# Half products of the k, v and q0 projections moved into the opening of a decoder layer, with the x tiles turned first

### What is the reference?

```python
mod = jnp.dot(jax.nn.silu(c), w_ada) + b_ada             # conditioning, per sequence
sh1, sc1, g1, sh2, sc2, g2 = jnp.split(mod[:, None, :], 6, axis=-1)
u = layer_norm(x) * (1 + sc1) + sh1
proj = jnp.dot(u, w_in)                                  # 2048 deep
q, k, v, glu_a, glu_b, gate_a, gate_b = jnp.split(proj, SPLITS, axis=-1)
q, k = rope(q, pos), rope(k, pos)
attn = attend(q, k, v)                                   # window 128, sinks
conv = silu(layer_norm(causal_depthwise(concat([conv_prev, glu_a * sigmoid(glu_b)]), w_dw, b_dw)))
merged = sigmoid(gate_a) * (attn @ w_br_attn) + sigmoid(gate_b) * (conv @ w_br_conv)
x = layer_norm(ALPHA * x + g1 * (merged @ w_out), ln1_gain, ln1_bias)
u2 = layer_norm(x) * (1 + sc2) + sh2
h = silu(u2 @ w_ffn_gate) * (u2 @ w_ffn_up)
x = layer_norm(ALPHA * x + g2 * (h @ w_ffn_down), ln2_gain, ln2_bias)
```

### Which lines change?

The x tiles are turned two after each conditioning block, so all ten are done before block 3 of the conditioning. After the two blocks of b = 3, the first eight of the sixteen chunks are known. Then the products of chunks 0 to 7 with the k, v and q0 weights are made, and ScalarE stores them raw in float32 (`rawK`, `rawV`, `rawQ`). The weight tiles of k, v and q0 are loaded as two halves. The products of chunks 8 to 15 follow later: k before the second glu unit, v after it, q0 between the last convolution groups (`LASTQ`). VectorE adds the raw halves, with the rotary steps in `rope_sum`. x has three buffers instead of two, the convolution state is loaded later, and the rotary tables too.

```diff
@@ -30,12 +30,13 @@
 
 def start_order():
 
-    out, t = [], 0
-    for k in range(16):
-        out.append(("ada", k % 2, k // 2))
-        if k in (1, 2, 3, 5, 6, 7, 9, 10, 11, 12):
-            out.append(("T", t))
-            t += 1
+    out = []
+    for b, tiles in enumerate(((0, 1), (4, 5), (8, 9), ())):
+        out += [("ada", 0, b)] + [("T", t) for t in tiles]
+        out += [("ada", 1, b)] + [("T", t) for t in (((2, 3), (6, 7), (), ())[b])]
+    out += [("H", "k"), ("H", "v"), ("ada", 0, 4), ("H", "q"), ("ada", 1, 4)]
+    for b in range(5, 8):
+        out += [("ada", 0, b), ("ada", 1, b)]
     return out
 
 
...
@@ -49,9 +50,9 @@
 
 NG = 32
 CONV_AT = {("glu", i, c): ((4 * i - 8, 4 * i - 7, 4 * i - 6)[c],) if c < 2 else (4 * i - 6, 4 * i - 5) for i in range(2, 8) for c in range(3)}
-CONV_AT |= {("v", 2): (24,), ("v", 5): (25,), ("v", 8): (26,), ("k", 0): (27,), ("k", 1): (28,), ("q", 0): (29,), ("q", 1): (30,), ("q", 2): (31,)}
-EARLY = {("glu", 3): (2, 0), ("glu", 4): (2, 1), ("glu", 5): (2, 2), ("glu", 6): (2, 3), ("glu", 7): (2, 4), ("v",): (2, 5), ("k",): (2, 6),
-         ("q", 0): (2, 7)}
+LASTQ = [("conv", 24), ("q", 0), ("conv", 25), ("conv", 26), ("q", 1), ("conv", 27), ("q", 2)] + [("conv", g) for g in range(28, NG)]
+EARLY = {("glu", i): (2, i - 1) for i in range(1, 8)}
+EARLY[("q", 0)] = (2, 7)
 MIDDLE = [("ada", v, b) for b in range(6) for v in (3, 4)][0:11]
 BEHIND = {3: ("ada", 4, 5), 5: ("ada", 3, 6), 7: ("ada", 4, 6), 9: ("ada", 3, 7), 11: ("ada", 4, 7)}
 
...
@@ -115,9 +116,10 @@
 
 
 def ring_order():
-    out = [("ada", v, b) for kind, v, b in [x for x in start_order() if x[0] == "ada"]]
-    out = out[:14] + [("glu", 1)] + out[14:]
-    for key in [("glu", i) for i in range(2, 8)] + [("v",), ("k",), ("q", 0)]:
+    out = [("ada", *x[1:]) if x[0] == "ada" else ("half", x[1]) for x in start_order() if x[0] != "T"]
+    out.insert(out.index(("ada", 1, 3)), ("half", "k"))
+    out.pop(out.index(("half", "v")) - 1)
+    for key in [("k",), ("glu", 1), ("v",)] + [("glu", i) for i in range(2, 8)] + [("q", 0)]:
         out.append(key)
         if key in EARLY:
             out.append(("ada", *EARLY[key]))
...
@@ -366,11 +368,14 @@
         kz = place("kz", [128, 4, 2, 1152], BF16, GLU)
         kTs = place("kTs", [128, 2, 128], BF16, TM + 9216)
         raw = [place(f"raw{i}", [128, 2, 1152], F32, RAW + 9216 * i) for i in range(2)]
-        xs = [place(f"xs{i}", [128, D], F32, YO + 8192 * i) for i in range(2)]
+        xs = [place(f"xs{i}", [128, D], F32, YO + 8192 * i) for i in range(3)]
+        rawV = place("rawV", [128, 10, 256], F32, YO + 6912)
+        rawK = place("rawK", [128, 2, 1280], F32, YO + 17152)
+        rawQ = place("rawQ", [128, 2, 1152], F32, TM)
         sgt = [place(f"sgt{i}", [128, 416], F32, QO + 1664 * i) for i in range(2)]
         g0R = place("g0R", [128, 4096], BF16, QO + 6656)
         gf = [place(f"gf{i}", [128, 384], F32, QO + 3328 + 1536 * i) for i in range(2)]
-        rt = [place(f"rt{i}", [128, 512], F32, TM + 2048 * i) for i in range(4)]
+        rt = [place(f"rt{i}", [128, 512], F32, QO + 10752 + 2048 * i) for i in range(2)]
         rq = [place(f"rq{i}", [128, 384], F32, DG + 1536 * i) for i in range(4)]
         kcT = [place("kcT0", [128, 16, 128], BF16, KO), place("kcT1", [128, 16, 128], BF16, DG + 2048)]
         vcb = place("vcb", [128, 16, 4, 65], BF16, GLU)
...
@@ -417,12 +422,14 @@
                     src = wa[key[1] * 8 + key[2]]
                 elif kind == "glu":
                     src = w1[key[1]]
+                elif kind == "half":
+                    src = w1[{"k": 8, "v": 9, "q": 10}[key[1]]][:, 0:2048]
                 elif kind == "k":
-                    src = w1[8]
+                    src = w1[8][:, 2048:4096]
                 elif kind == "v":
-                    src = w1[9]
+                    src = w1[9][:, 2048:4096]
                 elif kind == "q":
-                    src = w1[10 + key[1]]
+                    src = w1[10 + key[1]] if key[1] > 0 else w1[10][:, 2048:4096]
                 elif kind == "gate":
                     src = wgt[key[1]]
                 elif kind == "brw":
...
@@ -435,11 +442,10 @@
                     src = w5[key[1] * 8 + key[2] * 2 + key[3]]
                 else:
                     src = w5[16 + key[1]]
-                ring_in[n % NRING].up(e.dma_start(out=ring[n % NRING][:], in_=src), n)
+                dst = ring[n % NRING][:, 0:2048] if kind in ("half", "k", "v") or key == ("q", 0) else ring[n % NRING][:]
+                ring_in[n % NRING].up(e.dma_start(out=dst, in_=src), n)
 
             ident_in.up(e.dma_start(out=identb[:], in_=identd), "ident")
-            wt_in.up(e.dma_start(out=wt[:], in_=wdwd.rearrange("p (g w) -> p g w", w=36)))
-            wt_in.up(e.dma_start(out=ids[:], in_=idsd), "all")
             for key in ORDER:
                 if key == ("wo", 6):
                     pool.wait_ge(pe_done, ("gate", 15))
@@ -449,13 +455,15 @@
                     pool.wait_ge(pe_done, ("S", 31))
                     cache_in.up(e.dma_start(out=vcb[:], in_=vcd.rearrange("p (s g c) -> p s g c", g=4, c=65)), "all")
                 load(*key)
-                if key == ("ada", 0, 5):
+                if key == ("half", "q"):
                     g0_in.up(e.dma_start(out=g0R[:], in_=w1[0]), "all")
-                if key == ("ada", 1, 6):
+                    wt_in.up(e.dma_start(out=wt[:], in_=wdwd.rearrange("p (g w) -> p g w", w=36)))
+                    wt_in.up(e.dma_start(out=ids[:], in_=idsd), "all")
+                if key == ("glu", 2):
                     state_in.up(e.dma_start(out=XP[:, :, 0:128], in_=stTd), "all")
                 if key == ("q", 0):
                     mask_in.up(e.dma_start(out=mk[:], in_=maskd.rearrange("p (k c) -> p k c", c=256)), "pair")
-                if key == ("k",):
+                if key == ("q", 1):
                     pool.wait_ge(pe_done, ("conv", 21))
                     pool_done.up(e.memset(kz[:].rearrange("p h a c -> p (h a c)").bitcast(F32), 0.0), "kz")
                 if key == ("q", 2):
...
@@ -488,15 +496,16 @@
             c_in.up(e.dma_start(out=craw[:], in_=cT), "all")
             b_in.up(e.dma_start(out=bT[:], in_=badaT.rearrange("p (v c) -> p v c", v=6)), "all")
             for t in range(10):
-                if t >= 2:
-                    sp.wait_ge(act_done, ("z", t - 2))
-                    sp.wait_ge(xs_in[t % 2], t - 2)
-                xs_in[t % 2].up(e.dma_start(out=xs[t % 2][:], in_=xin[t]), t)
-                if t == 1:
+                if t >= 3:
+                    sp.wait_ge(act_done, ("z", t - 3))
+                    sp.wait_ge(xs_in[t % 3], t - 3)
+                xs_in[t % 3].up(e.dma_start(out=xs[t % 3][:], in_=xin[t]), t)
+                if t == 9:
                     const_in.up(e.dma_start(out=flg[:], in_=flagd))
                     const_in.up(e.dma_start(out=onesq[:], in_=onesd))
                     const_in.up(e.dma_start(out=cvT[:], in_=cvd.rearrange("p (i w) -> p i w", w=3)))
                     const_in.up(e.dma_start(out=sink[:], in_=sinkd.rearrange("p (i w) -> p i w", w=4)), "all")
+            sp.wait_ge(pe_done, ("vh", 9))
             rope_in.up(e.dma_start(out=identf[:], in_=identd))
             rope_in.up(e.dma_start(out=rcos[:], in_=ropec))
             rope_in.up(e.dma_start(out=rsin[:], in_=ropes), "all")
...
@@ -686,7 +695,25 @@
                     if kcs[-1] == 15:
                         pe_done.up(ins, u)
 
-            done, tiles = [0, 0], 0
+            def first_half(name):
+
+                rv = slot("half", name)[:, 0:2048].rearrange("p (k c) -> p k c", c=256)
+                if name == "v":
+                    for t in range(10):
+                        u = ("vh", t)
+                        p = ps[take(u, (2, 3, 4, 5, 6, 7))]
+                        pe.wait_ge(dve_done, ("u", 0 if t < 7 else 1, 7))
+                        group(p[:, 0:256], [(uT[:, kc, t * 128:(t + 1) * 128], rv[:, kc, :]) for kc in range(8)], u)
+                else:
+                    for c, (lo, hi) in enumerate(KCH if name == "k" else CH):
+                        for w in range(2):
+                            u = (name + "h", c, w)
+                            p = ps[take(u, (2, 3, 4, 5, 6, 7))]
+                            pe.wait_ge(dve_done, ("u", c // 2, 7))
+                            group(p[:, 0:hi - lo], [(rv[:, kc, w * 128:(w + 1) * 128], uT[:, kc, lo:hi]) for kc in range(8)], u)
+                release("half", name)
+
+            done = [0, 0]
 
             def glu0_to(k, g):
 
...
@@ -697,13 +724,13 @@
             for item in start_order():
                 if item[0] == "ada":
                     ada_cols(item[1], item[2], (0, 1))
-                    if item[1] == 0 and item[2] >= 6:
-                        glu0_to(item[2], 0)
-                        if tiles == 10:
-                            glu0_to(item[2], 1)
```

(153 more changed lines are left out.)

### What did one profiled run look like?

The page is one execution under the profiler, slowest core; times in us unless marked ns, Lnnn a source line. Parts: engine busy times, 40 slices in busy tenths (PEclk is TensorE's granted clock), DMA queues, the critical chain, the costliest instruction groups (busy, mean ns, idle before and its releaser), DMA issues.

```text
span 2131.5 us, 33819 instructions; the slowest of 8 cores (2120.2 to 2131.5 us)
## 1 busy us (share of the span) xinstructions
PE 1962.4 (92%) x14020; PEld 1168.3 (55%) x14020; DVE 784.4 (37%) x1437; ACT 441.3 (21%) x815; POOL 96.8 (5%) x175
## 2 busy tenths in 40 slices
PE   1239899999899999999999999999999999999997
PEld 1225567777556666654456666445666644566543
DVE  2353456788503222149831111342111133211188
ACT  2211122466560111105640001000000000010022
POOL 1100001000000000000000000000000000000000
PEclk9989999999999999999999999999999999999999
DMA  9995575668384585594367986333483333543522
GB/s 196 218 188 103 111 142 112 116 107 135 65 178 78 96 151 95 86 186 169 119 137 124 193 174 148 60 69 71 89 152 73 67 60 65 94 79 60 99 99 119
DMA packets 51559, 249.45 MB, mean 117 GB/s; under 512 B 10472, under 2 KB 20328, under 8 KB 23920
## 3 DMA queue, kind: packets, MB, share of 16 engines
q0 software_dynamic: 28448, 171.51, 47.7%
q1 hardware_dynamic: 22960, 75.77, 11.4%
HBM read 392.60 MB, written 30.88 MB: 199 GB/s over the span
## 4 chain that ended last, share of the span: by engine, by line
PE 79%; DMA 11%; DVE 6%; issue 2%; ACT 1%; POOL 0%; DVEq 0%; SPq 0%; ACTq 0%; POOLq 0%
PE quad L633 59%; PE quad L720 6%; DMA ring<-wa 5%; PE quad L941 4%; PE quad L853 3%; DMA xs<-xin 2%; PE quad L732 1%; PE quad L643 1%; DVE tW L1518 1%; PE quad L783 1%; DVE XR L1640 1%; DMA woR<-wo 1%; DMA XP<-gluD 1%; DVE tmp L1631 1%; DMA bias<-lngb 1%
## 5 line engine op out<-in xcount | busy, mean ns | idle before, releaser
L633 PE MATMUL quad<-mergedT,ring 128*128 128x384 bf16 x4224 | 688.9, 326 | 1.6 <-ACT tA L1208 1.6
L633 PEld LDWEIGHTS quad<-mergedT,ring 128*128 128x128 bf16 x4224 | 412.4, 98 | 274.7 <-issue 2.8
L633 PE MATMUL quad<-ring,hT 128*128 128x512 bf16 x1152 | 249.0, 379 | 0.0
L633 PE MATMUL quad<-uT,ring 128*128 128x384 bf16 x1344 | 220.4, 326 | 0.0
L633 PEld LDWEIGHTS quad<-ring,hT 128*128 128x128 bf16 x1152 | 112.7, 98 | 135.7
L633 PEld LDWEIGHTS quad<-uT,ring 128*128 128x128 bf16 x1344 | 131.4, 98 | 87.1 <-issue 0.3
L643 PE MATMUL quad<-csT,ring 128*128 128x17 bf16 x1536 | 46.6, 172 | 117.1 <-ACT uT L1034 60.0
L720 PE MATMUL quad<-uT,ring 128*128 128x384 bf16 (+2 forms) x864 | 149.3, 332 | 0.0
L1597 DVE TENSOR_TENSOR hT<-quad,tA 128x384 bf16<-128x384 f32 x66 | 36.8, 558 | 300.9 <-PE quad L633 294.2
L1597 DVE TENSOR_TENSOR hT<-quad,tB 128x384 bf16<-128x384 f32 x66 | 36.8, 557 | 300.3 <-PE quad L633 300.3
L1208 ACT ACTIVATE tA<-quad 128x384 f32<-128x384 f32 x66 | 32.5, 492 | 552.9 <-PE quad L633 552.9
(11 more groups left out here) (205 smaller groups left out, 1942.9 us busy)
## 6 DMA issues: line engine op xcount, KB each, us to landing
ring<-w POOLq DMA_DIRECT2D x75, 1024.0 KB, 10.5
ring<-wa POOLq DMA_DIRECT2D x48, 1024.0 KB, 18.1
ring<-wgt POOLq DMA_DIRECT2D x16, 1024.0 KB, 13.9
xs<-xin SPq DMA_DIRECT2D x10, 1024.0 KB, 14.6
XS<-xin SPq DMA_DIRECT2D x9, 1024.0 KB, 5.0
x1D<-XS SPq DMA_DIRECT2D x9, 1024.0 KB, 3.9
XR<-x1D SPq DMA_DIRECT2D x9, 1024.0 KB, 7.8
ring<-wbr POOLq DMA_DIRECT2D x8, 1024.0 KB, 10.2
```

The lines of the kernel that those rows point to most:

```text
L633: ins = e.matmul(out, lhsT=lhsT, rhs=rhs, start=(i == 0), stop=(i == len(pairs) - 1))
```

### What were the times without the change?

| | |
|---|---|
| median, lowest, highest of 3 runs | 2141.75, 2135.55, 2404.67 us |
| profiled execution: time, span | 2133.07 us, 2131.5 us (core 5) |
| TensorE, VectorE, ScalarE busy | 92%, 37%, 21% of the span |
| 0 to 160 us: TensorE busy | 39.6 us |
| 100 to 120, 120 to 140, 140 to 160 us: moved by DMA | 212, 197, 162 GB/s |
| 160 to 180, 180 to 200, 220 to 240 us: granted clock | 0.84, 1.00, 0.83 |
| 240 to 400 us: TensorE busy | 159.98 us |
| the same, VectorE busy | 91.66 us |

### Faster or slower?

About level: a run takes 0.49% more time than it did.

| | before | changed |
|---|---|---|
| median, lowest, highest | 2140.4, 2135.55, 2404.67 us (5 runs) | 2150.74, 2144.94, 2428.85 us (5 runs) |
| ratio, 95% interval | | 1.0049 [1.0034, 1.0064] |
| profiled execution: time, span | 2133.07, 2131.5 us | 2150.74, 2149.2 us |
| 80 to 140 us: share of DMA busy, GB/s | 1.04, 209 | 0.57, 96 |
| first glu unit ends (core 5) | 174.4 us | 195.2 us |

What follows compares the result with a forecast made beforehand. DMA was taken to bound the opening until about 160 us, TensorE the stretch from 174 to 391 us. Savings of 25 + 6 + 7 less 13 and 2 made 23 us: from 2141.75 to about 2117 us, range 2098 to 2132 us.

Steps and rivals of the forecast that it cites:

- half products leave the TensorE-bound stretch: 174 to 391 us: half of k (8.9 us), q0 (8.0 us) and ten v tiles (about 9 us) move out, saving some 25 us.
- the opening ends earlier: Opening, DMA-bound until about 160 us: half tiles replace the second glu tile and the convolution state leaves, saving 6 us.
- the wait for the second glu unit's way through DRAM vanishes: Around the second glu unit: k and v halves give its trip through DRAM time to end, saving 7 us.
- waits in the last convolutions: Last convolutions: VectorE has 31 us of work against some 18 us of TensorE work, so TensorE waits about 13 us.
- handover at the start of k: Start of k: the halves' own handover costs perhaps 2 us.
- its other side: Opening: k and v halves hold two of four ring slots, last conditioning weights land 25 us later; time about 2150 us.

### Why was the prediction wrong?

The forecast was a gain of 23 us, to 2117 us, with 2098 to 2132 us as its range; the kernel became 0.49% slower, 2150.74 us, a ratio of 1.0049 [1.0034, 1.0064].

**The main cause.** All weights pass through a ring of four slots, which are refilled, in order, only when TensorE releases them. In the kernel before, ten x tiles and the conditioning blocks alternate, so that a slot comes free every 9 us or so (ten times between 23.8 and 109.3 us). In the changed kernel TensorE turns the x tiles for 84 us (19.5 to 103.5 us) with only four conditioning blocks between them, one every 19 us, and then makes 28.5 us of half products (11.67 + 8.90 + 7.96), while slots are held or stand full. The loads behind a blocked one in the same queue wait too. DMA sets the pace of the opening. In the kernel before it was full until 160 us; in the changed one it stood idle for 25.6 of the 60 us from 80 to 140, and the conditioning weights came 19.6 us later (the last block at 189.2 instead of 169.6 us). With the three half tiles in buffers of their own, at the same places in the queue, DMA idled 6.4 us of the 60, the first glu unit ended at 176.3 instead of 195.2 us, and the kernel took 0.9954 of the time before instead of 1.0049.

**Step by step**, on core 5, up to the first attention scores:

| term | forecast | measured |
|---|---|---|
| half products leave the TensorE-bound stretch | -25 us | -25.4 us, by the times of the moved matmuls |
| the opening ends earlier | -6 us | +20.8 us |
| the wait for the second glu unit's way through DRAM vanishes | -7 us | -9.2 us |
| waits in the last convolutions | +13 us | +28.3 us |
| handover at the start of k | +2 us | none |
| sum | -23 us | +14.5 us |

- *Half of k, v and q0, 25 us, leaves the stretch that TensorE bounds.* Right. All of k and v and half of q0 left the stretch behind the last glu unit (17.8 + 18 + 8 = 43.8 us), and 18.4 us of them, the second halves of k and v, came into the stretch ahead of it.
- *The opening ends 6 us earlier, since it moves nearly the same bytes.* This is the step that failed most, by 27 us. The bytes were right: 33.7 MB before and 33.6 MB after, up to the end of the first glu unit. DMA's busy time there even fell, from 0.99 x 174.4 = 172.7 us to 0.86 x 195.2 = 167.9 us. But the bytes were taken to flow without a pause. That needs a free slot at all times, and the slots hang on TensorE's order of work. The prediction named a ring that stands still as its other side (the last conditioning weights 25 us later) and gave it too little weight. The time that it gave for this side, about 2150 us, is what was measured, but its own terms don't add up to it: 25 us later there, 25 us of waits in the last convolutions and 2 us of handover, less 25 and 7 us, make 20 us more than 2141.75, some 2162 us. That the figure matches is luck.
- *The changed order of x tiles costs nothing.* This was taken for granted without a term, and it was wrong: with that order and the third x buffer alone in the kernel before, the first glu unit ended 12.5 us later and the ratio was 1.0043 [1.0027, 1.0059]. It cannot be added to the other number: the changed kernel carries this hole and the half tiles' hole in one stretch of idle DMA, and how the 20.8 us divide between the two was not isolated.
- *The k and v products around the second glu unit cover its way through DRAM.* Right. From the end of the first glu unit to the conditioning block behind the last it took 154.4 us before and 165.2 us after, and in the latter TensorE is busy without a gap. Less 18.4 us for the second halves of k and v and 1.6 us for two conditioning blocks, both now made there, that is 145.2 us, or 9.2 us less. The hole itself was 7.5 us; the rest goes with the granted clock, which behind the hole was down to 0.83 of full speed (220 to 240 us of the kernel before).
- *In the last convolutions VectorE has 31 us of work and TensorE waits 13 us.* This is the other step that failed, by 15 us. VectorE's work was sized right: with one wait moved away it was busy 31.35 of 32 us. What TensorE loses by it was not, and a wait was left out. From that conditioning block to the scores it took 62.7 us before and 45.6 us after; by work alone it should have been 62.7 - 17.8 (k) - 18 (v) - 8 (half of q0) - 1.6 (two conditioning blocks) = 17.3 us. Of the missing 28.3 us, 10.7 us is VectorE's wait for the last store of the glu results, which the change put in front of the diagonal builds. The forecast knew that the last glu result takes 12.8 us to reach DRAM, and gave it no time in the sum. Moving only that wait behind the first q0 chunk brought the stretch to 34.9 us and took the ratio from 1.0049 to 1.0015 [1.0003, 1.0026]. The other 17.6 us, against 13, are what VectorE's own work costs, with TensorE's clock in it: the stalls took that to 0.80 of full speed even with the wait moved (362 to 394 us), and how much of the 17.6 us this makes was not isolated.

With both faults mended, the half tiles outside the ring and the wait moved, two runs took 2118.72 and 2119.29 us beside 2135.75 us before. So the idea is worth some 17 us on this kernel, and the way it was built cost 27 us. The profiled pair differs by 17.7 us at the end, 3 us more than at the scores, while the ratio stands for 10.5 us. The pair is an extreme one: the profiled run of the changed kernel was the slowest of three (2150.74, 2149.56, 2144.94 us), and that of the kernel before, at 2133.07 us, was faster than the 2135.55 us that its other runs took at best. Where those last 3 us of the pair come from was not isolated.

### What carries over to other kernels?

Work put into a DMA-bound stretch is free only if DMA keeps running during it: count the buffers that are free while the new work runs, in microseconds of transfer, and compare them with the length of the work (four slots of about 6 us here, against 28.5 us behind 84 us in which a slot came free every 19 us). A buffer that holds the operand of the filler work should not come out of the ring that feeds the bound; whether a deeper ring would have done as well was not run. And when code is reordered, look at each wait that stands at the head of an in-order queue: what stands behind it now, and has its event happened by then? That goes for the queues that issue transfers too: here a load that needed no slot stood behind one that waited 17.77 us for its own.

### What did the runs show of the hardware?

**A megabyte written with a cast costs DMA twice a plain one.** The DMA queues of the kernel before from 20 to 160 us (packets, MB written, share of 16 engines):

```profile
q0 software_dynamic: 6499, 18.41, 81.3%
q1 hardware_dynamic: 1911, 9.84, 22.8%
```

The weights (q0) are read as float32 and written as bfloat16; the x tiles (q1) are float32 on both sides. That is 0.813 x 140 / 18.41 = 6.2 us of all 16 engines for a written MB of the first and 0.228 x 140 / 9.84 = 3.2 us of the second. Counted by the bytes that are read the two are alike, 3.1 and 3.2 us, since a float32 tile is twice its bfloat16 copy. The first queue also carried the convolution state in short packets, so 6.2 us is a mean. It goes with this that the changed kernel moved 252 GB/s with x tiles in the mix (60 to 80 us) and 169 GB/s with weights alone (160 to 200 us), both at a full share. Time in such an opening is to be counted by the share of DMA busy, not by GB/s: the 19.2 us of idle share that came back gave back 18.9 us.

**A small VectorE copy took ten times as long beside a GpSimd memset.** The copy at 358.10 us took 4.39 us, where the median of its eight is 0.39 us, and GpSimd's timeline of the changed kernel has

```profile
358.39 3.96 POOL L468 MEMSET kz<- 128x4608 f32 x1
```

By the Trainium skill (SBUF — State Buffer, "SBUF: two separate sides") the two engines share a port pair that one of them holds for a whole instruction while the other fully blocks. The trace agrees in length: the copy ends 0.1 us after the memset. By its records the copy starts 0.3 us ahead of the memset and is still the one that is held up, so which of the two comes first is not shown. The same pair of 4.39 and 3.96 us stands in the kernel before, so it explains no difference, but it is 4 us at the head of the way from the last glu unit to the scores.

**Short stalls cost TensorE twice.** In the changed kernel, after a wait of 4.41 us, the granted clock was 0.50 from 365 to 370 us, which is the lower of its two levels (1.2 of 2.4 GHz), and 16 matmuls of 384 columns took 4.60 us. From 370 to 375 us it was 0.92, and the next 16 took 2.76 us. The Trainium skill (TensorE: Matmul & The Clock Gate, Part 1) says that the halved clock is the default and that activity releases it; the trace agrees, with 0.50 behind the stall and 0.92 once TensorE had worked again.
